# A hybrid decoder step: the gate chain, the decay factors and the query norm computed in the projection stage

**Profile.** One profiled execution on the slowest core, in us unless ns is written; L12 is line 12 of the kernel. 1 busy time (PEld: TensorE's weight loads), 2 busy tenths in 40 slices (PEclk: granted clock), 3 DMA queues, 4 the chain that ended last, 5 costly groups with the idle time before them and its releaser, 6 DMA issues. The chain is left out here.

```text
span 1216.8 us, 17824 instructions
## 1 busy us (share of the span) xinstructions
PE 1083.6 (89%) x6099; PEld 875.8 (72%) x6099; DVE 825.7 (68%) x1067; ACT 549.4 (45%) x672; POOL 276.0 (23%) x206
## 2 busy tenths in 40 slices
PE   5999999898279787888978999579999999999996
PEld 4889999795157444566656887468888888888884
DVE  6706999286855554665535434679988988988983
ACT  4312221321732332433324120157877877877772
POOL 4111222101700000000000000014535545545531
PEclk9999999999568587999998999779999999999998
DMA  6301111201101355555446221299999999876633
GB/s 220 63 18 36 52 44 44 73 1 29 39 3 32 97 156 157 169 168 163 130 138 264 81 92 70 92 360 373 401 314 315 399 396 388 299 215 202 181 112 53
DMA packets 96816, 195.86 MB, mean 161 GB/s; under 512 B 18539, under 2 KB 72144, under 8 KB 84444
## 3 DMA queue, kind: packets, MB, share of 16 engines
q1 hardware_dynamic: 88684, 165.96, 39.1%
q0 software_dynamic: 7776, 27.99, 8.9%
q10 hardware_dynamic: 288, 1.05, 0.2%
HBM read 209.12 MB, written 23.89 MB: 192 GB/s over the span
## 5 line engine op out<-in xcount | busy, mean ns | idle before, releaser
L2234 PE MATMUL ps<-low,hgT_hi 128*128 128x512 f32 x352 | 139.1, 395 | 0.0
L184 PE MATMUL ps<-hT_hi,wz_hi 128*128 128x352 f32 x384 | 128.1, 333 | 0.0
L184 PE MATMUL ps<-hT_lo,wz_hi 128*128 128x352 f32 x384 | 124.8, 325 | 0.0
L184 PE MATMUL ps<-hT_hi,wz_lo 128*128 128x352 f32 x384 | 124.7, 325 | 0.0
L2145 DVE TENSOR_TENSOR low<-wg,wg_hi 128x2048 fp32r<-128x2048 f32 x44 | 100.6, 2286 | 10.8 <-PE ps L2235 9.8
L2024 POOL DMA_INDIRECT out_y_rows<-yo,scol x22 | 55.9, 2542 | 193.1 <-ACT yo L2092 175.0
L471 DVE SCALAR_TENSOR_TENSOR Z<-Z,tapT 128x512 f32<-128x512 f32 (+29 forms) x89 | 97.4, 1135 | 3.3
L2155 DVE TENSOR_TENSOR low<-wu,wu_hi 128x2048 fp32r<-128x2048 f32 x44 | 98.7, 2283 | 0.6 <-ACT wu_hi L2064 0.6
L2165 DVE TENSOR_TENSOR low<-wd,wd_hi 128x2048 fp32r<-128x2048 f32 x42 | 95.6, 2286 | 0.2 <-ACT wd_hi L2070 0.2
L384 ACT COPY Z<-ps 128x352 f32<-128x352 f32 x48 | 21.7, 453 | 153.7 <-PE ps L184 153.7
L1593 POOL DMA_DIRECT2D normed_rows<-h x9 | 4.9, 543 | 365.5 <-DVE h L1656 365.5
(11 more groups left out here) (446 smaller groups left out, 2530.1 us busy)
## 6 DMA issues: line engine op xcount, KB each, us to landing
wg<-in_exp_w_gate SPq DMA_DIRECT2D x44, 1024.0 KB
wu<-in_exp_w_up SPq DMA_DIRECT2D x44, 1024.0 KB
wd<-in_exp_w_down SPq DMA_DIRECT2D x44, 1024.0 KB
kpg<-in_cache_k SPq DMA_DIRECT2D x128, 128.0 KB, 2.0
vpg<-in_cache_v SPq DMA_DIRECT2D x128, 128.0 KB, 2.5
wz<-in_w_in SPq DMA_DIRECT2D x16, 512.0 KB, 4.2
out_y_rows<-x SPq DMA_DIRECT2D x9, 512.0 KB, 2.6
x<-in_x_prompt SPq DMA_DIRECT2D x8, 512.0 KB, 12.0
```

Source lines behind the costliest of these rows:

```text
L184: i = e.matmul(out, a, b, start=(k == n == 0), stop=(k == len(pairs) - 1 and n == 2))
L2234: e.matmul(ps[:, 2 * b + n, :], rows_hi[:, k, :], low(b, c)[:, k - c * KC // 2, :], start=False, stop=False)
```

**Starting point.**

| what | value |
|---|---|
| median of 3 executions | 1220.96 us (1218.69 to 1224.12) |
| the profiled execution | 1218.77 us |
| its span in the profile | 1216.8 us |
| TensorE matmuls busy | 1083.6 us (89%) |
| VectorE busy | 825.7 us (68%) |
| ScalarE busy | 549.4 us (45%) |
| GpSimd busy | 276.0 us (23%) |
| 190 to 290 us: VectorE busy, granted clock | 66.87 of 100 us, 0.83 to 1.00 |
| 300 to 340 us: TensorE busy, granted clock | 11.68 of 40 us, 0.50 |
| 340 to 390 us: TensorE busy, granted clock | 45.85 of 50 us, 0.53 to 1.00 |

**Task.**

```python
h = rms_norm(x, p['norm1_g'])
z = h @ p['w_in']
(g_q, g_k, g_v, g_g, g_a, f_q, f_k, f_v, f_f, c_a, c_b, p_u) = jnp.split(z, IN_SPLITS, axis=-1)
log_alpha = jax.nn.log_sigmoid((g_a @ p['gla_w_a2'] + p['gla_b_a'])) / GLA_TAU   # gate chain
o_gla, gla_state = gla_run(gla_s0, gheads(g_q), gheads(g_k), gheads(g_v), gheads(log_alpha))
# gla_run: b = cumsum(la) in a chunk; q * exp(b), k * exp(-b), state decay exp(b_last)
fq = rms_norm(fheads(f_q), p['fox_q_norm_g'])
fk = rms_norm(fheads(f_k), p['fox_k_norm_g'])
log_f = jax.nn.log_sigmoid(f_f + p['fox_b_f'])
# fox: softmax(fq @ fk.T * HEAD_DIM**-0.5 + cumsum(log_f)[q] - cumsum(log_f)[k]) @ fv
u = c_a * jax.nn.sigmoid(c_b)
o_conv = silu(layer_norm(causal_dwconv(concat[conv_prefix, u], conv_w, conv_b)))  # 31 taps
x = x + concat[o_gla, o_fox, o_conv, o_pool] @ p['w_out']
x = x + hier_moe(rms_norm(x, p['norm2_g']))
```

**Modification.** The small tile is projected first. The gate chain, its scan, the factors' exponentials and the scan of the forget values run during the projections; the differences to each tile's middle and the products with queries and keys go to GpSimd. The attention's queries aren't normalised: their squares are summed per token and head, and the inverse root is the factor in the operation that takes the scores out of PSUM. The query's own forget sum, the same for a whole row of the softmax, is left out there. The keys' transposes for both groups are taken turn about, one set emptied by VectorE and one by ScalarE.

```diff
-Z_ORDER = (ZCA, ZCB, ZCA + 1, ZCB + 1, ZFQ, ZFQ + 1, ZFK, ZFK + 1, ZQ, ZQ + 1, ZK, ZK + 1, ZG, ZG + 1, ZPU, ZPU + 1)
+Z_ORDER = (ZCA, ZCB, ZCA + 1, ZCB + 1, ZK, ZK + 1, ZQ, ZQ + 1, ZFQ, ZFQ + 1, ZFK, ZFK + 1, ZG, ZG + 1, ZPU, ZPU + 1)
...
+        la, tmp, bsum = m.Z[:, ZG:ZG + 2, :], m.Z[:, ZFQ:ZFQ + 2, :], m.Z[:, ZFK:ZFK + 2, :]
...
-        TAIL_AT, MEAN_AT, VAR_AT, NORM_AT = SIG_AT[1] + 4, 36, 39, 38
-        fox_norms = [(z, g, n) for z, g in ((ZFQ, m.fqg8[:]), (ZFQ + 1, m.fqg8[:]), (ZFK, m.fkg[:]), (ZFK + 1, m.fkg[:]))
-                     for n in range(NCH)]
+        TAIL_AT, MEAN_AT, VAR_AT, NORM_AT = SIG_AT[1] + 7, 40, 42, 42
+        LA_AT, DECAY_AT = NCH + 1, SIG_AT[1] - 2
+        Q_AT = of_group(ZFQ)
+        fox_norms = [(z, n) for z in (ZFK, ZFK + 1) for n in range(NCH)]
...
-        ALONE = TAPS // 2
+        ALONE = 10
...
(projections, GpSimd, among its splits of the weights)
+                    if i == 3 + 3:
+                        e.wait_ge(la_s, 1)
+                        for c in range(2):
+                            bp, bs = parts(bsum)
+                            tp, ts_ = parts(tmp)
+                            e.tensor_tensor(tp[:, c], bp[:, c], m.mid[:, c, 0:NT - 1].unsqueeze(2).broadcast_to([P, NT - 1, P]), ALU.subtract)
+                            d = e.tensor_tensor(ts_[:, c], bs[:, c], m.mid[:, c, NT - 1:NC].unsqueeze(2).broadcast_to([P, DEC_B, DEC_L]), ALU.subtract)
+                        d.then_inc(la_d, 1)
+                    if i == 3 + 7:
+                        e.wait_ge(la_e, 3)
+                        e.wait_ge(z_out, filled(ZK + 1))
+                        e.tensor_tensor(KE, KE, tmp, ALU.mult).then_inc(gla_scaled, 1)
+                    if i == 3 + 9:
+                        e.wait_ge(z_out, filled(ZQ + 1))
+                        e.tensor_tensor(QE, QE, la, ALU.mult).then_inc(gla_scaled, 1)
...
(projections, ScalarE, after the eviction of chunk n)
+                        if z in (ZFQ, ZFQ + 1):
+                            i = n - Q_AT
+                            if i >= 2:
+                                e.wait_ge(q_ms, i - 1)
+                            e.activation(hsq[:, i % 2, :], here, ACT.Square).then_inc(q_sq, 1)
+                            e.activation(m.Z[:, z, cols(n % NCH)], here, ACT.Copy, scale=m.fqg8[:, 0:1]).then_inc(z_out, 1)
+                        elif z in (ZQ, ZQ + 1):
+                            e.activation(m.Z[:, z, cols(n % NCH)], here, ACT.Copy, scale=HD ** -0.5).then_inc(z_out, 1)
...
+                    if n == LA_AT:
+                        e.wait_ge(la_x, 6)
+                        e.activation(tmp, la, ACT.Abs)
...
+                    if n == LA_AT + 2:
+                        e.activation(tmp, tmp, ACT.Ln, bias=1.0).then_inc(la_t, 1)
...
+                    if n == DECAY_AT:
+                        e.wait_ge(la_d, 1)
+                        e.activation(la, tmp, ACT.Exp, scale=1.0 / TAU).then_inc(la_e, 1)
...
(projections, VectorE, ahead of the convolution taps)
+                e.wait_ge(la_t, 1)
+                e.scalar_tensor_tensor(out=la, in0=la, scalar=0.0, in1=tmp, op0=ALU.min, op1=ALU.subtract)
+                e.drain()
+                for c in range(2):
+                    e.tensor_tensor_scan(bsum[:, c, :], m.reset[:], la[:, c, :], 0.0, ALU.mult, ALU.add)
...
+                e.tensor_tensor(m.dlm, m.last, m.mid, ALU.subtract).then_inc(la_s, 1)
                 gated(0)
...
(projections, TensorE)
+                def decays(n):
+                    if n >= 4:
+                        e.wait_ge(la_x, n - 3)
+                    e.matmul(ps[:, n % 4, 0:CH], m.wa2[:, n // NCH * P:n // NCH * P + P], m.ZS[0:RANK, cols(n % NCH)],
+                             start=True, stop=True).then_inc(la_mm, 1)
+                def row_sums(i):
+                    e.wait_ge(q_sq, i + 1)
+                    c, n, x = i // NCH, i % NCH, hsq[:, i % 2]
+                    for t0, w in row_pieces(n):
+                        at, o = H * (t0 // P) + 2 * c, t0 % P
+                        mm = e.matmul(ps[o:o + w, 0, at:at + 2], x[:, t0 - n * CH:t0 - n * CH + w], m.headmean[:, 0:P:HD],
+                                      start=True, stop=True, skip_group_check=True)
...
(gla_pool_norms, TensorE: the gate matmuls, the wait for the factors and 17 small transposes ahead of the scores are gone or moved)
-                e.wait_ge(k_ready, 1)
                 for t in range(NT):
...
                         i = e.transpose(ps[0:r, 4 + t % 2, c * P:c * P + P], KE[:, c, toks(t)], m.ident[:])
                     i.then_inc(ket_mm, 1)
-                e.wait_ge(q_ready, 1)
+                    if t >= 2:
+                        e.wait_ge(kt_out, t - 1)
+                    for c in range(2):
+                        i = e.transpose(ps[0:r, t % 2, c * P:c * P + P], m.Z[:, ZFK + c, t * P:t * P + r], m.ident[:])
+                    i.then_inc(kt_mm, 1)
...
                 scores(0)
                 scores(1)
+                e.wait_ge(st_in, 16 * (H + 1))
...
+                for t in range(NT):
+                    r = rows_of(t)
+                    i = e.transpose(ps[0:r, 7, H * t:H * t + H], fx[F4, t * P:t * P + r], m.ident[F4, F4])
+                i.then_inc(f_mm, 1)
...
(fox, VectorE)
-                                                        in1=ck[:, h, 512 * g:512 * g + w], op0=ALU.add, op1=ALU.subtract)
+                                                        in1=ck[:, h, 512 * g:512 * g + w], op0=ALU.mult, op1=ALU.subtract)
```

More of the change, by code:

```diff
@@ L55 @@
 ZQ, ZK, ZG, ZFQ, ZFK, ZCA, ZCB, ZPU = range(0, 16, 2)
-Z_ORDER = (ZCA, ZCB, ZCA + 1, ZCB + 1, ZFQ, ZFQ + 1, ZFK, ZFK + 1, ZQ, ZQ + 1, ZK, ZK + 1, ZG, ZG + 1, ZPU, ZPU + 1)
+Z_ORDER = (ZCA, ZCB, ZCA + 1, ZCB + 1, ZK, ZK + 1, ZQ, ZQ + 1, ZFQ, ZFQ + 1, ZFK, ZFK + 1, ZG, ZG + 1, ZPU, ZPU + 1)
+NC = NT - 1 + DEC_B
 FROW = 32
@@ L231, in projections @@
         ctail = cst[0:NS]
+        qstd = sb("q_std", [P, (NT - 1) * H + 2 * NS])
         junk = m.Z[:, ZCA, 0:D]
@@ L241, in projections @@
         ysq = u
+        la, tmp, bsum = m.Z[:, ZG:ZG + 2, :], m.Z[:, ZFQ:ZFQ + 2, :], m.Z[:, ZFK:ZFK + 2, :]
+        QE, KE = m.Z[:, ZQ:ZQ + 2, :], m.Z[:, ZK:ZK + 2, :]
+        F4 = slice(FROW, FROW + H)
+        fx, ft = m.ZS, m.CF
         ps_t, ps_v, ps_z = m.ps[:, 0:2, :], m.ps[:, 2:4, :], m.ps[:, 4:8, :]
@@ L255, in projections @@
         squares, meansq, roots = sem("squares"), sem("meansq"), sem("roots")
+        la_mm, la_x, la_t, la_s, la_d, la_e, f_x, f_t = (sem(n) for n in ("la_mm", "la_x", "la_t", "la_s", "la_d", "la_e", "f_x", "f_t"))
+        gla_scaled, q_sq, q_ms, q_root = sem("gla_scaled"), sem("q_sq"), sem("q_ms"), sem("q_root")
         consts, g1_in, tap_in = sem("consts"), sem("g1_in"), sem("tap_in")
@@ L262, in projections @@
         cols = lambda n: slice(n * CH, (n + 1) * CH)
-        filled = lambda tile: (Z_ORDER.index(tile) + 1) * NCH
+        filled = lambda tile: (Z_ORDER.index(tile) + 2) * NCH
+        of_group = lambda tile: filled(tile) - NCH
         SIG_AT = (filled(ZCB), filled(ZCB + 1))
-        TAIL_AT, MEAN_AT, VAR_AT, NORM_AT = SIG_AT[1] + 4, 36, 39, 38
-        fox_norms = [(z, g, n) for z, g in ((ZFQ, m.fqg8[:]), (ZFQ + 1, m.fqg8[:]), (ZFK, m.fkg[:]), (ZFK + 1, m.fkg[:]))
-                     for n in range(NCH)]
+        TAIL_AT, MEAN_AT, VAR_AT, NORM_AT = SIG_AT[1] + 7, 40, 42, 42
+        LA_AT, DECAY_AT = NCH + 1, SIG_AT[1] - 2
+        Q_AT = of_group(ZFQ)
+        fox_norms = [(z, n) for z in (ZFK, ZFK + 1) for n in range(NCH)]
         NN = len(fox_norms)
@@ L272, in projections, with row_pieces @@
         assert NORM_AT >= filled(ZFK + 1) and NORM_AT + NN < ALL and VAR_AT + 1 < PU_AT
-        ALONE = TAPS // 2
+        ALONE = 10
+        def row_pieces(n):
+            t0, end = n * CH, (n + 1) * CH
+            while t0 < min(end, SEQ):
+                w = min(P - t0 % P, end - t0)
+                yield t0, w
+                t0 += w
         splits = [(wv_hi[:, c], wv_lo[:, c], wv[:, c]) for c in (slice(0, KC // 2), slice(KC // 2, KC))]
@@ L278, in projections, with parts @@
         splits += [(wz_hi[:, f % 2], wz_lo[:, f % 3], wz[:, f % 3]) for f in range(NZ)]
+        def parts(x):
+            return (x[:, :, 0:SEQ].rearrange("p c (n t) -> p c n t", t=P),
+                    x[:, :, SEQ:TOK].rearrange("p c (n t) -> p c n t", t=DEC_L))
         with nc.Block() as block:
@@ L299, in _ @@
                     if f >= 3:
-                        e.wait_ge(z_done, NCH * (f - 2))
+                        e.wait_ge(z_done, NCH * (f - 1))
                     e.dma_start(wz[:, f % 3, :, :], w_rows[:, :, c:c + P]).then_inc(wz_in[f % 3], 16)
@@ L378, in _ @@
                     e.wait_ge(z_done, n + 1)
-                    if n < NZ * NCH:
-                        z = Z_ORDER[n // NCH]
+                    if n < NCH:
+                        e.copy(m.ZS[:, cols(n)], ps_z[0:FROW + H, n % 4, 0:CH]).then_inc(z_out, 1)
+                    else:
```

(188 more changed lines are left out.)

10 lines of the change are left out of this document (removed).

**Predicted.** It took the projections as bound by TensorE and the next stage by a chain through three engines. From 1221 us, 25 saved and 2.5 paid gave about 1198 us, range 1185 to 1211 us.

**Effect.** Run time went down by 1.7%.

The changed kernel takes 1199.95 us (median of 4, 1198.19 to 1202.05) against 1222.54 us beside it: 22.6 us less by the medians. The ratio of the runs is 0.9834, 95% interval 0.9807 to 0.9862, which is worth about 20 us. Its profiled execution took 1202.05 us, with a span of 1200.1 us, 16.7 us under the span before. The execution in that trace is the longest of its four and the one in the trace before is close to the shortest of its own, so the traces differ by less than the medians.

A forecast was written before the change was run, and what follows sets the result against it.

The forecast's parts named there:

- The head of the second stage: Second stage, last key norm to first masked scores: moving the gate chain into the projections turns 50 us into about 25.
- The transposes with their evictions: Head of the second stage: nine tiles, two evictions of 372 ns each, on two engines, some 11 us with TensorE's share.
- The scores, small transposes and small operations of VectorE: Head of the second stage, before the first mask: two scores, small transposes and VectorE's small factors, about 13 us more.
- The projections pay 2 to 3 us net: Projections: gate matmuls and query row sums come in, six norm chunks leave; a net cost of 2 to 3 us.
- late wait of 21.0 us: Projections, VectorE before the layer norm's scaling: this wait takes the shift of the taps, about 21 us.
- The row sums: Projections, TensorE: the query's sums add 22 small matmuls at 344 ns, 7.6 us.
- The shift of the taps: Projections, VectorE: the convolution taps move by about 21 us, taken by the wait before the layer norm's scaling.
- Six norm chunks leave, with VectorE's tail: Projections: six norm chunks go, with VectorE's tail behind the last chunk; part of the 2 to 3 us net.
- From the mask on, and in attention, nothing changes: After the first mask the second stage runs as before; the scores' eviction in attention keeps its shape and cost.
- The other side: Projections: layer norm's mean waits on VectorE, growth over 30 us gives about 1228 us; chance of slower 0.05.

**Why the prediction was right, and where it was not.**

The forecast was 1198 us; 1199.95 us was measured. The gain is 22.6 us by the medians and some 20 us by the ratio, where 22.5 were forecast; that they meet so closely is in part luck. The two traces, term by term, show 16.7 us: 25.6 us saved in the head of the second stage, 10.1 us paid in the projections, and 1.2 us less behind the first mask. The cause is twofold. The gate chain (gate matmul, log-sigmoid, scans, exponentials, factors) no longer stands at the head of the second stage, and the attention's queries are no longer normalised in the projections. With the chain alone put back the kernel took 1211.44 us: its move is worth 11.5 us by the medians. The traces show 10.4 us of it: 25.1 us saved in the head, 17.7 us paid in the projections, and 3.0 us less behind the first mask. The rest of the change without that move takes 0.9926 of the time before, about 9 us less, of which the projections show 7.5 us. Leaving the query norm out of the kernel before, and nothing else, ends the projections 7.0 us sooner, at a ratio of 0.9927.

**The head of the second stage: 50 us become about 25.** Right in size: 49.7 us became 24.1 us. The terms were not. The transposes with their evictions, put at 11 us, took about 5 (from 307.5 us): TensorE was at full clock there, at 272 to 285 ns for one, while the transposes of the kernel before, at 432 ns, lie in a stretch that was granted 0.50 of it. The scores, small transposes and small operations of VectorE, put at 13 us, took 19 (312.3 to 331.3 us). In them VectorE's small operations alone took 15.7 us, from 315.65 us to the mask at 331.29 us, of which only 5.5 us are their own. GpSimd's pooling sums now run beside them; before, the sums ran from 308.1 to 331.8 us, after the sample mask and ahead of the rest of these operations. With those sums held back until the states were scaled, the same operations took 5.5 us, the head 13.8 us, and the kernel 1192.76 us. So two errors of some 6 us, one each way, cancelled: that the head came out at 25 is luck.

**The projections pay 2 to 3 us net.** This is the step that failed: they grew by 10.1 us. The prediction let the late wait of 21.0 us on VectorE, before the layer norm's scaling, take the shift of the convolution taps. That wait is not in front of the taps' consumer. It stands behind the layer norm's mean, which TensorE takes at a fixed place in its order, four chunks later than before. At the mean there was hardly any room: VectorE waited 1.27 us for it in the kernel before. TensorE came to the mean's place about 26 us later than before (240.7 against 214.7 us by ScalarE's eviction of the chunk ahead of it), but the taps ended 36.7 us later, and so TensorE stood for 10.0 us. With the lower clock after it, the stop cost 12.9 us, and the 15.1 us that VectorE still waits before the scaling bought nothing. The sum put this stop at nothing, and it is the term that it lacked. The runs split the 10.1 us: the rest of the change, without the chain, shortens the projections by 7.5 us; the chain without GpSimd's large operations lengthens them by 5.6 us; and those operations add 12.0 us. Without the last the projections would have ended 1.9 us sooner than before. The row sums, priced at 344 ns for each of 22, 7.6 us, took 5.4 us.

**The shift of the taps, put at about 21 us.** The start was right: the convolution's first gate begins 20.7 us later (122.83 against 102.14 us). The end was 36.7 us late. Between them lie the forget scan and its step (3.5 us) and VectorE standing still beside GpSimd, which got the differences and the two products of 5.7 us each. One tap took 5.77 us beside such a product, where 1.27 us is the usual: it ran from 166.27 to 172.04 us, the product from 165.24 to 170.96. With GpSimd's large operations left out or cut to 32 columns the taps ended 16.1 us sooner, TensorE's wait was gone, and the projections ended at 295.2 us, 12.0 us sooner. So the late start fitted in four chunks, and the slowing beside GpSimd did not. The Trainium skill, "SBUF — State Buffer", section "Who interferes with whom", says that a VectorE instruction with two SBUF inputs contends with a GpSimd one that reads SBUF, and that the port pair they share is an exclusive lock. The tap agrees: it began 1.03 us after the product and ended only 1.08 us after the product's end. The small operations of the second stage were slowed as well, 15.7 against 5.5 us; the costliest of them, the sample mask, reads one SBUF tensor and a scalar per partition.

**Six norm chunks leave, with VectorE's tail.** Right in kind, and one of the two causes: with the query norm alone left out of the kernel before, the projections end 7.0 us sooner.

**From the mask on, and in attention, nothing changes.** Right: 44.9 became 44.1 us from the mask to the stage's end, and 825.1 became 824.7 us from there to the end.

**The other side,** projections that grow by over 30 us as the mean waits on VectorE, came to pass at a third of its size and for the reason given, GpSimd's large products among it, though they held up the taps and not the evictions.

**What to carry to other kernels.**

A wait of an engine is slack only for work that has no other meeting point ahead of that wait: look for the first consumer of what you delay, its fixed place in the other engine's order, and how long the two waited for each other there. Work handed to GpSimd was not free for VectorE here, where both read SBUF: price such a pair as if they took turns, and look at what a chain's removal makes run side by side. A duration of TensorE read in a stretch of low granted clock doesn't hold where the same work follows a busy stretch, as the transposes show (432 ns at 0.50, 272 to 285 ns at 1.00).

**What the hardware showed.**

- VectorE's eight sample-mask operations (32x256, one SBUF tensor and a scalar per partition) took 7.11 us beside GpSimd's sums and 2.17 us without: 3.3 times. The first of them ran from 315.65 to 318.67 us and the sum beside it from 314.87 to 318.52 us. GpSimd's own first sum took 3.65 us in both.
- Ten us without work on TensorE were followed by the layer norm's mean at a granted clock of 0.50, the lower level: its matmuls took 6.4 us, and 3.7 us in the run without the stop. So the stop cost 12.9 us and not 10.0. The Trainium skill, "TensorE: Matmul & The Clock Gate", section "Part 1: The HAM clock gate (the "warmup" mystery)", says that an idle array falls to 1.2 GHz; the mean of 0.74 from 240 to 260 us, and 0.50 from 250 to 255 us, against 1.00 from 240 to 260 us in the run without the stop, agree.
- The nine tiles of key transposes at full clock, four of them a tile, with evictions on two engines, were done in under 5 us (307.5 to 312.1 us).
